# A recurrent layer's units in another order, begun behind five projection tiles, with projection and gate products in separate PSUM banks

**Profiler page.** How to read it: one execution, slowest core, us unless ns; L and a number is a source line. 1 busy time by engine, 2 the same in 40 slices (tenths; PEclk the granted TensorE clock), 3 DMA queues, 4 the chain that set the end, 5 groups by cost and what they waited for, 6 DMA issues and landing times.

```text
span 1167.1 us, 14701 instructions
## 1 busy us (share of the span) xinstructions
PE 1033.5 (89%) x5476; PEld 566.2 (49%) x5477; DVE 367.6 (31%) x780; ACT 239.6 (21%) x462; POOL 115.4 (10%) x185
## 2 busy tenths in 40 slices
PE   5999999888997889998789879996978998999783
PEld 1344554444454665554444445553446654654441
DVE  4623300546646310000001574477261001000018
ACT  1320100101504001110001241893140111011112
POOL 5030600030000020000000230000000001000120
PEclk9999999988998899999999989998979999999997
DMA  9989670456745397999999662212083999999993
GB/s 332 393 248 335 216 237 0 163 174 261 259 174 221 148 357 251 402 408 414 413 413 413 283 253 72 72 72 72 1 331 144 370 401 410 412 369 401 412 416 125
DMA packets 118747, 316.56 MB, mean 271 GB/s; under 512 B 8649, under 2 KB 9834, under 8 KB 112476
## 3 DMA queue, kind: packets, MB, share of 16 engines
q1 hardware_dynamic: 105584, 286.32, 64.2%
q0 software_dynamic: 10336, 27.44, 7.2%
q10 hardware_dynamic: 2764, 1.92, 0.6%
HBM read 300.35 MB, written 15.31 MB: 270 GB/s over the span
## 4 chain that ended last, share of the span: by engine, by line
PE 67%; DMA 11%; DVE 7%; ACT 5%; SPq 4%; issue 3%; DVEq 2%; POOL 0%; ACTq 0%; POOLq 0%
PE ps L521 22%; PE ps L769 19%; PE ps L680 7%; PE ps L801 7%; PE ps L750 6%; DMA W<-in_moe_w_up 5%; DMA W<-in_ada_w 2%; SPq L330 2%; PE ps L551 2%; PE ps L538 2%; DMA mods<-in_ada_w 2%; SPq L335 1%; DMA W<-y_rows,row_i 1%; ACT hT L1131 1%; DMA y_rows<-hT 1%
## 5 line engine op out<-in xcount | busy, mean ns | idle before, releaser
L521 PE MATMUL ps<-hT,W 128*128 128x384 f32 (+1 forms) x596 | 197.8, 491 | 3.0 <-ACT hT L1131 3.0
L769 PE MATMUL ps<-W,hT 128*64 128x256 f32 x1280 | 147.0, 390 | 15.1 <-DMA W<-in_moe_w_up 13.7
L521 PEld LDWEIGHTS ps<-hT,W 128*128 128x128 f32 x596 | 112.4, 190 | 87.5 <-issue 9.6
L769 PE MATMUL ps<-W,mods 128*64 128x256 f32 x1152 | 132.8, 391 | 17.3 <-DMA W<-in_moe_w_up 13.8
L1630 DVE TENSOR_TENSOR mods<-mods,ps 128x256 f32<-128x256 f32 x38 | 15.6, 420 | 387.8 <-ACT mods L1188 387.6
L801 PE MATMUL ps<-W,mods 128*64 128x512 f32 x608 | 136.3, 593 | 0.0
L769 PEld LDWEIGHTS ps<-W,hT 128*64 128x64 f32 x1280 | 94.0, 141 | 64.2 <-issue 22.7
L769 PEld LDWEIGHTS ps<-W,mods 128*64 128x64 f32 x1152 | 84.1, 141 | 62.3 <-issue 25.1
L680 PE MATMUL ps<-W,hT 128*128 128x512 f32 x192 | 87.3, 613 | 10.7 <-DVE hT L1875 9.6
L801 PEld LDWEIGHTS ps<-W,mods 128*64 128x64 f32 x608 | 43.1, 137 | 75.4 <-issue 71.9
L750 PE MATMUL ps<-E,h 128*128 128x256 f32 x288 | 68.1, 396 | 7.4 <-DVE E L1559 5.0
(11 more groups left out here) (288 smaller groups left out, 955.3 us busy)
## 6 DMA issues: line engine op xcount, KB each, us to landing
W<-in_moe_w_gate SPq DMA_DIRECT2D x32, 2048.0 KB, 13.6
W<-in_moe_w_up SPq DMA_DIRECT2D x32, 2048.0 KB, 15.7
W<-in_moe_w_down SPq DMA_DIRECT2D x32, 2048.0 KB, 16.0
mods<-in_ada_w SPq DMA_DIRECT2D x30, 1024.0 KB, 5.0
W<-in_ada_w SPq DMA_DIRECT2D x18, 1024.0 KB, 10.1
W<-in_a_in_w SPq DMA_DIRECT2D x6, 2048.0 KB, 13.0
W<-in_c_in_w SPq DMA_DIRECT2D x4, 2048.0 KB, 8.4
y_rows<-hT POOLq DMA_DIRECT2D x44, 128.0 KB, 5.3
```

The lines of the kernel that those rows point to most:

```text
L521: last = nc.tensor.matmul(out, a, b, start=(i == 0), stop=(i == len(pairs) - 1))
L769: last = nc.tensor.matmul(ps[64 * fh:64 * fh + 64, B_GU[r], col:col + 256], tok[:, k // 4, k % 4, :], w[:, k, 256 * fh:256 * fh + 256], st ...
```

**Starting point.**

| | us |
|---|---|
| median of 3 runs | 1168.93 (1168.30 to 1169.14) |
| the profiled execution | 1168.69 |
| its span | 1167.1 |
| TensorE busy | 1033.5 |
| VectorE busy | 367.6 |
| ScalarE busy | 239.6 |

**Task.**

```python
def odd_mixer(h, o, h0):
    u = h @ c_in_w[o]                                   # 1024 -> 2048
    gate_u, xr = jnp.split(u, 2, axis=-1)
    xr = dwconv_centred(xr, rg_conv_w[o], rg_conv_b[o])  # 4 taps
    hf = rglru_scan(xr, rg_wa[o, 0], ..., reverse=False)
    hb = rglru_scan(xr, rg_wa[o, 1], ..., reverse=True)
    y = (hf + hb) * gelu(gate_u)
    return y @ c_out_w[o], stack([hf[:, -1], hb[:, 0]])

def rglru_scan(x, wa, ba, wx, bx, lam, h0, reverse):
    r = sigmoid(blockdiag(x, wa) + ba)
    i = sigmoid(blockdiag(x, wx) + bx)
    log_a = -8.0 * r * softplus(-lam)
    a = exp(log_a)
    b = sqrt(maximum(-expm1(2.0 * log_a), 0.0)) * (i * x)
    ...                                                  # h0 enters at the first step
    return scan of h[t] = a[t] * h[t-1] + b[t]           # over time, or reversed
```

**Modification.** The order of the units becomes forward low, backward low, forward high, backward high. All projection tiles go to banks 0 to 3 (`t % 4`), so that tiles 4 to 7 wait for the taps of the tile four before; the gate products keep banks 4 to 7. TensorE issues tiles 0 to 4, unit 0, tiles 5 to 7, unit 1, tiles 8 to 10, unit 2, tiles 11 to 13, unit 3, tiles 14 and 15; before it was tiles 0 to 8, unit 0, tile 9, unit 1, tiles 10 and 11, unit 2, tiles 12 and 13, unit 3, tiles 14 and 15. Centre taps, taps and gelu are spread between the units on ScalarE and VectorE, and gelu comes two, two and four at a time, where it was three, three and two. The work tiles rr, ri, ra, rt are halved by the parity of the unit instead of by its column blocks. The addition of the directions moves from joined into the backward unit's scan, and VectorE's order at the end is unit_mul(3), joined(0), unit_square(3), unit_scan(3), joined(1). The numbers and sizes of the products, activations and scans stay as they were.

```diff
--- before.py
+++ after.py
@@ -277,7 +277,7 @@
         ODD_ORDER = (2, 3, 0, 1)
         TBANK = ((3, 4, 5, 6, 7, 0), (0, 1, 2, 3, 4, 5))
         NR = 4
-        UNITS = ((0, 0), (0, 1), (1, 0), (1, 1))
+        UNITS = ((0, 0), (1, 0), (0, 1), (1, 1))
         SPEC = [(n, a, 0) for n in range(2) for a in range(2)] + [(n, a, c) for n in range(2) for a in range(2) for c in (1, 2)]
         NBODY = NE // 2
         BT = 2 * TC
@@ -1036,12 +1036,11 @@
                 i, m = divmod(t, 4)
                 if m == 0:
                     pe.wait_ge(in_ld[i % 2], 16 * (len(IN_ORDER) // 2 + i // 2 + 1))
-                if 8 <= t < 12:
-                    pe.wait_ge(s["odd_dve"], t - 7)
+                if 4 <= t < 12:
+                    pe.wait_ge(s["odd_dve"], t - 3)
                 elif t >= 12:
                     pe.wait_ge(s["odd_act"], t - 3)
-                bank = t if t < 8 else t % 4
-                mm(ps[:, bank, 0:T], [(wblk[:, i % 2, k, m * P:(m + 1) * P], hT[:, k, :]) for k in range(KD)]).then_inc(s["odd_mm"], 1)
+                mm(ps[:, t % 4, 0:T], [(wblk[:, i % 2, k, m * P:(m + 1) * P], hT[:, k, :]) for k in range(KD)]).then_inc(s["odd_mm"], 1)
 
             def gates_unit(u):
 
@@ -1054,19 +1053,20 @@
                         mm(ps[:, 4 + t % 4, 0:T], [(bd[d][:, g, m, :], xrT[:, m, :])]).then_inc(s["rg_mm"], 1)
                         t += 1
 
-            for t in range(9):
+            for t in range(5):
+                odd_tile(t)
+            pe.wait_ge(s["odd_dve"], 4)
+            pe.wait_ge(s["bd_ld"], 8 * 16)
+            gates_unit(0)
+            for t in range(5, 8):
+                odd_tile(t)
+            gates_unit(1)
+            for t in range(8, 11):
                 odd_tile(t)
             pe.wait_ge(s["odd_dve"], 8)
-            pe.wait_ge(s["bd_ld"], 8 * 16)
-
-            gates_unit(0)
-            odd_tile(9)
-            gates_unit(1)
-            odd_tile(10)
-            odd_tile(11)
             gates_unit(2)
-            odd_tile(12)
-            odd_tile(13)
+            for t in range(11, 14):
+                odd_tile(t)
             gates_unit(3)
             odd_tile(14)
             odd_tile(15)
@@ -1291,9 +1291,10 @@
             A(spt[:, 1, :], spt[:, 0, :], ACT.Exp, scale=-1.0).then_inc(s["sp_exp"], 1)
             act.wait_ge(s["rg_lamok"], 2)
             A(spt[:, 3, :], spt[:, 2, :], ACT.Ln).then_inc(s["sp_exp"], 1)
-            for t in range(8):
-                act.wait_ge(s["odd_mm"], t + 1)
-                A(xrT[:, t, :], ps[:, t, 0:T], ACT.Identity, bias=parR[:, 32 + t:33 + t], scale=parR[:, 16 + t:17 + t]).then_inc(s["odd_act"], 1)
+            def centre(ts):
+                for t in ts:
+                    act.wait_ge(s["odd_mm"], t + 1)
+                    A(xrT[:, t, :], ps[:, t % 4, 0:T], ACT.Identity, bias=parR[:, 32 + t:33 + t], scale=parR[:, 16 + t:17 + t]).then_inc(s["odd_act"], 1)
 
             def gelu(ts):
                 for t in ts:
@@ -1308,37 +1309,40 @@
                     for m in range(4 * hf, 4 * hf + 4):
                         t = 8 * u + 4 * g + m - 4 * hf
                         act.wait_ge(s["rg_mm"], t + 1)
-                        dst = (rr if g == 0 else ri)[:, m, :]
+                        dst = (rr if g == 0 else ri)[:, 4 * (u % 2) + m - 4 * hf, :]
                         A(dst, ps[:, 4 + t % 4, 0:T], ACT.Sigmoid, bias=parR[:, 40 + 16 * g + 8 * d + m:41 + 16 * g + 8 * d + m]).then_inc(s["rg_sig"], 1)
 
             def decays(u):
                 d, hf = UNITS[u]
                 act.wait_ge(s["rg_lamok"], 3)
                 act.wait_ge(s["rg_sig"], 8 * u + 8)
-                for m in range(4 * hf, 4 * hf + 4):
-                    A(ra[:, m, :], rr[:, m, :], ACT.Exp, scale=s_rg[:, 8 * d + m:8 * d + m + 1]).then_inc(s["rg_a"], 1)
-                for m in range(4 * hf, 4 * hf + 4):
-                    A(rt[:, m, :], rr[:, m, :], ACT.Tanh, scale=s_rg[:, 8 * d + m:8 * d + m + 1]).then_inc(s["rg_a"], 1)
+                for f, dst in ((ACT.Exp, ra), (ACT.Tanh, rt)):
+                    for j in range(4):
+                        m, at = 4 * hf + j, 4 * (u % 2) + j
+                        A(dst[:, at, :], rr[:, at, :], f, scale=s_rg[:, 8 * d + m:8 * d + m + 1]).then_inc(s["rg_a"], 1)
 
             def root(u):
-                hf = UNITS[u][1]
+                at = slice(4 * (u % 2), 4 * (u % 2) + 4)
                 act.wait_ge(s["rg_b"], u + 1)
-                A(rt[:, 4 * hf:4 * hf + 4, :], rt[:, 4 * hf:4 * hf + 4, :], ACT.Sqrt).then_inc(s["rg_sq"], 1)
-
+                A(rt[:, at, :], rt[:, at, :], ACT.Sqrt).then_inc(s["rg_sq"], 1)
+
+            centre(range(0, 5))
             sigmoids(0)
             decays(0)
+            centre(range(5, 7))
+            root(0)
+            centre(range(7, 8))
             sigmoids(1)
-            root(0)
             decays(1)
-            gelu(range(0, 3))
+            gelu(range(0, 2))
+            root(1)
             sigmoids(2)
-            root(1)
             decays(2)
-            gelu(range(3, 6))
+            gelu(range(2, 4))
+            root(2)
             sigmoids(3)
-            root(2)
             decays(3)
-            gelu(range(6, 8))
+            gelu(range(4, 8))
             root(3)
             act.wait_ge(s["fin_mm"], 1)
             A(fin_row, ps[0:16, 6, 0:P], ACT.Copy).then_inc(s["fin_ev"], 1)
@@ -1820,67 +1824,80 @@
             v.drain()
             V.tensor_scalar(s_rg, spt[:, 3, :], -8.0, None, ALU.mult).then_inc(s["rg_lamok"], 1)
 
-            for t in range(8):
-                dst = xrT[:, t, :]
-                v.wait_ge(s["odd_act"], t + 1)
-                for tap, sh in ((0, -2), (1, -1), (3, 1)):
-                    for lo, hi in SEGS:
-                        a, b = max(lo, lo - sh), min(hi, hi - sh)
-                        last = V.scalar_tensor_tensor(dst[:, a:b], ps[:, t, a + sh:b + sh], parR[:, 8 * tap + t:8 * tap + t + 1],
-                                                      dst[:, a:b], ALU.mult, ALU.add)
-                    if tap != 3:
-                        v.drain()
-                last.then_inc(s["odd_dve"], 1)
+            def taps(ts):
+                for t in ts:
+                    dst = xrT[:, t, :]
+                    v.wait_ge(s["odd_act"], t + 1)
+                    for tap, sh in ((0, -2), (1, -1), (3, 1)):
+                        for lo, hi in SEGS:
+                            a, b = max(lo, lo - sh), min(hi, hi - sh)
+                            last = V.scalar_tensor_tensor(dst[:, a:b], ps[:, t % 4, a + sh:b + sh], parR[:, 8 * tap + t:8 * tap + t + 1],
+                                                          dst[:, a:b], ALU.mult, ALU.add)
+                        if tap != 3:
+                            v.drain()
+                    last.then_inc(s["odd_dve"], 1)
+
+            def places_of(u):
+
+                hf = UNITS[u][1]
+                return slice(4 * hf, 4 * hf + 4), slice(4 * (u % 2), 4 * (u % 2) + 4)
 
             def unit_mul(u):
-                ms = slice(4 * UNITS[u][1], 4 * UNITS[u][1] + 4)
+                ms, at = places_of(u)
                 v.wait_ge(s["rg_sig"], 8 * u + 8)
-                V.tensor_tensor(ri[:, ms], ri[:, ms], xrT[:, ms], ALU.mult)
+                V.tensor_tensor(ri[:, at], ri[:, at], xrT[:, ms], ALU.mult)
 
             def unit_square(u):
 
-                ms = slice(4 * UNITS[u][1], 4 * UNITS[u][1] + 4)
+                at = places_of(u)[1]
                 v.wait_ge(s["rg_a"], 8 * u + 8)
-                V.tensor_tensor(rr[:, ms], ra[:, ms], ra[:, ms], ALU.mult)
-                v.drain()
-                V.scalar_tensor_tensor(rt[:, ms], rr[:, ms], 1.0, rt[:, ms], ALU.add, ALU.mult)
-                v.drain()
-                V.tensor_scalar(rt[:, ms], rt[:, ms], -1.0, 0.0, ALU.mult, ALU.max).then_inc(s["rg_b"], 1)
+                V.tensor_tensor(rr[:, at], ra[:, at], ra[:, at], ALU.mult)
+                v.drain()
+                V.scalar_tensor_tensor(rt[:, at], rr[:, at], 1.0, rt[:, at], ALU.add, ALU.mult)
+                v.drain()
+                V.tensor_scalar(rt[:, at], rt[:, at], -1.0, 0.0, ALU.mult, ALU.max).then_inc(s["rg_b"], 1)
 
             def unit_scan(u):
                 d, hf = UNITS[u]
-                ms = slice(4 * hf, 4 * hf + 4)
+                ms, at = places_of(u)
                 v.wait_ge(s["rg_sq"], u + 1)
-                V.tensor_tensor(ri[:, ms], ri[:, ms], rt[:, ms], ALU.mult)
-                v.drain()
-                out = fwd if d == 0 else rr
-                for m in range(4 * hf, 4 * hf + 4):
+                V.tensor_tensor(ri[:, at], ri[:, at], rt[:, at], ALU.mult)
+                v.drain()
+                out, o0 = (fwd, 4 * hf) if d == 0 else (rr, 4 * (u % 2))
+                for j in range(4):
+                    m = 4 * hf + j
                     for lo, hi in SEGS:
                         init = 0.0 if lo == 0 else parR[:, 88 + 8 * d + m:89 + 8 * d + m]
```

(20 more changed lines are left out.)

**Outcome.**

| | before | after |
|---|---|---|
| median, us | 1168.62 (1168.06 to 1169.14, 4 runs) | 1157.93 (1156.99 to 1160.90, 4 runs) |
| profiled execution, us | 1168.69 | 1157.62 |
| its span, us | 1167.1 | 1155.9 |

What follows compares the result with a forecast made beforehand. It took TensorE to bound the stage until tile 15 ends, then the recurrence. Idle time of 8 us and a slow start of 3.2, with a us or less from fewer stalls, made 11.5 us: 1157.5 us expected, 1155.0 to 1161.5.

Steps and rivals of the forecast that it cites:

- The idle time: TensorE between tile 15 and the first joined product: 9.57 us idle, of which about 8 us would go.
- The two conditions beside it: Gate weights, wanted 21 us earlier, are there in time; unit 3 ends at most 19.6 us after tile 15.
- The reason for it: Before the first joined product: TensorE idles because the third unit, completing the low blocks, comes late on ScalarE and VectorE.
- The slow head of the first pass: Output projection: first pass takes 23.80 us, the second 20.62; without a long pause before it, 3.2 us go.
- A us or less from fewer stalls on TensorE: Projection tiles and gate products up to tile 15: TensorE stays nearly gapless, so tile 15 ends near 793 or a us earlier.
- The sum, 11.5 us: Whole kernel: 8 us of idle time plus 3.2 of slow start, with a us or less from fewer stalls.
- The way to the other side: VectorE runs scan 0 ahead of taps 6 and 7, delaying tile 10; each unit slips 5 us, 1173 us; slower: 0.03.

Runs made afterwards that it cites:

- second trace of before: The kernel before, unchanged, run once more for another trace: 1167.90 us in one run.

**Why the prediction came out right, and what in it was wrong.**

What set the time: the output projection of the recurrent layer can't start before the first joined product, which VectorE computes when the recurrence of the low column blocks is complete, tile 15 of the projection has ended, and VectorE's queue has come to it. Before the change TensorE ended tile 15 and then stood idle for 9.57 us, in both traces taken of it; after, for 1.94 us. These 7.63 us are the main cause of the gain. The layer as a whole, from the last addition into x ahead of it to the end of the output projection, takes 160.22 us instead of 168.75 and 168.36.

**The idle time, predicted to shrink by 8 us: right**, at 7.63. After the change VectorE waits 7.95 us for tile 15, and what is left is the joined product itself, 1.76 us, and the hand-over. The two conditions beside it held as well: the gate weights were there for unit 0, which began at 711.83 us as tile 4 ended, and the second joined product came 17.5 us behind tile 15 (790.77 to 808.27), where 19.6 was the bound and the second pass began 24.6 us behind it.

**The reason for it, that the unit which completes the low blocks comes third and late: wrong in what was late.** Before the change that unit's scan ended at 792.57 us, half a us ahead of tile 15. What came between it and the joined product was VectorE's queue: the last unit's product and square and the addition of the two directions, 8.2 us up to 800.72. VectorE in the trace of before (line 1865 ends the scan, 1838 is the last unit's product, 1871 the addition, 1875 the joined product; the square lies between 1838 and 1871):

```profile
792.40 0.17 DVE L1865 COPY W<-h 128x4 f32<-128x4 f32 x1 [0.44 <-issue]
792.68 1.76 DVE L1838 TENSOR_TENSOR W<-W 128x1536 f32<-128x1536 f32 x1
...
798.89 1.75 DVE L1871 TENSOR_TENSOR E<-E,h 128x1536 f32<-128x1536 f32 x1
800.72 1.76 DVE L1875 TENSOR_TENSOR hT<-E,W 128x1536 f32<-128x1536 f32 x1
```

The runs take this apart. With the new order of units alone, and VectorE's sequence as before but for the addition, which came with the scan, the idle time was still 7.37 us (1164.34 us against 1170.00). With the joined product moved ahead of that product and square, and nothing else, it was 1.94 us (1158.87). With the old order of units, the start behind five tiles instead of nine, and the joined product ahead of the square, it was 1.94 us too (1156.98). So the new order isn't needed where the units start early, nor the early start where the order is new. What all kernels with 1.94 us have in common is that the joined product stands ahead of the last unit's square. That the joined product moved ahead of the last unit's product and square would by itself, in the kernel before, have given most of the gain is an estimate, and was not run: with the scan over at 792.57 and the addition (1.83 us) next, the joined product could start at about 794.5 instead of 800.72, and leave about 3.3 of the 9.57 us of idle time. The Trainium skill, "TensorE: Matmul & The Clock Gate", section "Architectural detail: the array is 16× 32×32, not 1× 128×128", says that ScalarE and VectorE work strictly first in, first out. The trace of the kernel with the new order alone agrees: all that the joined product waits for was there at 791.16 us, as tile 15 ended, and it started at 796.63, when the queue had come to it.

**The slow head of the first pass, predicted to vanish for 3.2 us: mis-sized.** The pass took 22.53 us after, against 23.80 in the first trace of before, a gain of 1.27 us; against the second trace, with 22.26, there is none. The step took the one reading of before for a constant, and took a pause of 1.94 us for none. In the trace after, the granted clock was 1.00 up to the pause of 1.94 us and 0.57 over 4 us at the head of that pass, so part of these 4 us ran at 1.2 GHz instead of 2.4. The pass takes 20.84 us only where the clock stays up: in both kernels whose gap was filled with products of constants (the changed one, 1158.62 us, and the one before, 1164.90 us, in one run each), and in one of three with the gap of 1.94 us left open (22.53, 22.54 and 20.84). The same page of the Trainium skill, section "HAM oscillation — how this bites in real kernels", ties the fall of the clock to pauses of TensorE; the trace agrees that a pause comes before it, 9.57 us in both traces of before and 1.94 us in the one after. The same page of the Trainium skill says in its section "What's actually happening" that the gate's observation runs free of the kernel, so that the same kernel meets it at another point each time. No run here shows the mechanism; the different passes behind equal pauses fit it.

**A us or less from fewer stalls on TensorE: right, at 0.8 us.** TensorE still waits about 0.35 us in a unit's gate products for a table load and the first sigmoid, now in all four units alike (5.67 us for a unit's products, where they take 5.32 without the wait). Before, it waited in three of the four units, between the fourth and the fifth of the eight gate products, for 0.35, 0.49 and 0.50 us. The last of these in the trace of before:

```profile
779.88 2.85 PE L521 MATMUL ps<-W,mods 128*128 128x384 f32 x8 [0.50 <-ACT h L1312]
```

From a unit's first gate product to the next projection tile it was 5.16, 5.78, 5.93 and 5.93 us before and 5.50 to 5.51 us in each unit after, 0.8 us less in all. From the first projection product to the end of tile 15 it was 105.57 and 107.26 us before, and 106.51 after. The second trace of before and the one after both began the projection at a low clock (0.57 and 0.58 in the 4 us from 684.50), and between these two the stretch is 0.75 us shorter; the first trace of before had no such slow head in the projection, which is why its stretch is the shortest of the three although TensorE waited more.

**The sum, 11.5 us, and the time, 1157.5: right in size, and in part by luck.** In the traces the layer gave 8.53 us against the first trace of before and 8.14 against the second. The 8.53 are 7.63 of idle time, 1.27 of the first pass and 0.57 ahead of the projection, less 0.94 from the first projection product to tile 15. That is 3 us less than its terms promised: 1.9 us at the head of the first pass, 0.4 of idle time, and the rest by the slow head of the projection in the trace after. Against the second trace of before, where the projection began as slowly, 3.4 us are missing, and the head of the first pass, which gave nothing, accounts for about all of it. The medians lie 10.7 us apart. What is left over, 2.2 to 2.6 us, lies outside the layer, where all kernels run the same code, and the prediction had not argued it; the time came within half a us of the forecast because of it. Over eight traces the time outside the layer was 995.7 to 998.5 us; the trace after lies at the lower end, the two of before at 998.4 and 997.9. Part of it can be named: a stretch of 128 expert products took 15.72 or 14.03 us, and another 15.61 to 15.72 or 14.03, from one execution to the next. Whether a bias towards the shorter stretches comes with the change isn't settled; one trace of a kernel is too few for that. But the medians of the three other kernels with the new order or the early start, too, lie further below the kernel before than their layers do: 5.7 us against 2.4 to 2.8 with the new order alone, 11.1 against 7.4 to 7.8 with the joined product moved as well, 13.0 against 8.9 to 9.3 with the early start in the old order. These times are set against the 1170.00 us of the kernel before on their chip, the layers against its two traces. The cause of the surplus is open.

**The way to the other side, taps 6 and 7 behind scan 0 holding up tile 10: did not happen.** The taps ended at 742.13 us, and tile 10, two tiles after 738.32, came at about 748.6. Tiles in four banks and gate products in four others cost TensorE nothing here.

**What to carry to other kernels.**

Where one engine waits for the first of several results, look at what stands between that result's last input and its own start in the queue of the engine that makes it: here 8.2 us of other work, and in the kernel with the new order one move of one instruction gave 5.4 of the 7.6 us of idle time that the whole change took away. Reordering the units or starting them early buys slack, and slack beyond the next fixed limit (tile 15) buys nothing: either of them brought the idle time to 1.94 us, and both together did no better. And a slow head behind a pause is a draw, not a constant: take its price from several traces, and don't expect it to go as long as a pause of 2 us is left (it stayed in two of three kernels).

**What the runs showed of the hardware.**

Equal pauses of TensorE didn't cost the same. Behind 9.57 us of idle time the 48 instructions of the pass took 23.80 and 22.26 us, behind 7.37 us 23.20, behind 1.94 us 22.53, 22.54 and 20.84, behind none 20.84 twice. With products of constants, which nothing reads, in the 9.6 us of idle time of the kernel before, the clock stayed up: the pass then took 20.84 us, and the layer 166.89 us instead of 168.36 and 168.75. The whole kernel took 1164.90 us instead of 1168.01, in one run of each; about half of that difference lies outside the layer.
